# A hybrid DeltaNet kernel: the columns of its 16x16 blocks spread by VectorE instead of TensorE, and other PSUM banks for the second weight strip

## The chip, the cores and the metric

One core of a Trainium2 chip runs the kernel. The metric is the device time of one execution in microseconds (us). In the rows and in the text PE is TensorE's matrix products, PEld its weight loads, DVE is VectorE, ACT is ScalarE, POOL is GpSimd and SP is SyncE. SBUF is the on-chip memory with 128 partitions, PSUM the accumulation memory that PE writes, in 8 banks of 512 float32 a partition.

## The reference

One layer with two passes (128 context tokens and 512 latent tokens, 640 together) that share weights. The combined input projection `u = h @ w_in` feeds a gated DeltaNet with 8 heads, a neighbourhood attention and gates; a merge and a SwiGLU follow. The change touches one piece of the DeltaNet, the inverse of a unit lower triangular matrix for each head, direction and chunk of 64 tokens:

```python
kb = k * beta[..., None]
lmat = jnp.where(strict, jnp.einsum('nbhid,nbhjd->nbhij', kb, k) * decay, 0.0)
eye = jnp.eye(c, dtype=jnp.float32)
tinv = lax.linalg.triangular_solve(lmat + eye, jnp.broadcast_to(eye, lmat.shape),
                                   left_side=True, lower=True, unit_diagonal=True)
u = tinv @ (v * beta[..., None])
w = tinv @ (kb * jnp.exp(gc)[..., None])
```

Everything is float32. The large products are done on PE with each operand split into a rounded part and the small rest.

## The kernel before

The order of work is written out by hand, one program for each engine. Each engine counts its steps on a semaphore of its own (`pe_dn`, `act_dn`, `dve_dn`), every step has a name, and `wait(dve_dn, "lo 1")` waits until DVE has done the step of that name. Nothing is scheduled by a planner.

The eight heads of the DeltaNet are a loop written out: `head(0, "first")`, six times `head(h, "mid")`, `head(7, "last")`. While DVE and ACT work on the triangular inverse and the scan of a head, PE fills its time with the projection of later data. That filler is cut into strips of 128 output columns (`STRIPS`; in a middle head: q, extra strip 0, k, extra strip 1, v, z, extra strip 2). A strip is 8 blocks, one for each 128 rows of the weight, and a block is 6 matrix products of 320 columns, drawn as three pairs in the rows (`dense`, L1309). A strip needs the rounded half of its weights from ACT ("hi n", L2214) and the small half from DVE ("lo n", L2903), and collects in two neighbouring PSUM banks, which ACT copies out afterwards (`raw_out`, L2066 to L2068, and `extra_out`, L2171 or L2177). `before` says how many blocks stand ahead of each product of the inverse: 12 ahead of P4 in every head.

The inverse of a head is done for 10 matrices of 128x128 side by side (5 token tiles in 2 directions, `U` = 10), from small blocks to large:

1. "L" (L2909, DVE) makes the scaled matrices `LNT`. "L32" gathers their 32x32 diagonal blocks in one tile of 320 columns, two quarters of the partitions by DVE (L2913) and two by ACT (L2218).
2. "L own" and "L16" (L2919, L2921) pick from them the 16x16 diagonal blocks, 160 columns.
3. "L16 big", "L16 small" (L2924, L2926) split these into a rounded part and the rest. "V" (L2936, ten operations) multiplies each column of a block with a pattern that is one in a single row. "R" (L1548, PE, 8 products with a matrix of ones in its 16x16 blocks) sums over the 16 partitions of a block, so that each partition holds the whole columns of its block; the result lies in PSUM banks 5 to 7.
4. "X one" (L2938) sets the unit matrix. "lo 1" (L2903), "v rows" and "v ctx" (L2943, L2944) follow on DVE; the first is for the second strip, the others read what PE turned in "turn k v" (L1538).
5. Fifteen rounds of "term t" and "lane t" (L2956, L2958) eliminate one column each. Then "X3" (L2965) and its transposes (L2970).
6. "P4 wide" (L1554, PE, into PSUM bank 5) begins the next larger level; it waits for X3. The levels P4, Y4, P5, Y5, P6, Y6 follow, then the scan over the tiles.

On PE the order up to there is: 2 blocks of the first strip, "turn k v", its 6 other blocks, R, 12 blocks of the second and third strip, P4 wide. `sums_free` is the wait of a strip for its banks.

Of the kernel before, what the change touches and what calls it, by code (L numbers as in the profile page):

```python
# [14 lines left out]
P = 128  # L15
# [26 lines left out]
LE, GE, GT, LT, ID, ONE, SIXTEEN = range(7)  # L42
NSQ = 7
ROW_GROUP = 3
CELLS = 9 * 15 + 1
# [70 lines left out]
def pe_steps():  # L116
    names = ["turn k v", "R"]
# [48 lines left out]
def dve_steps():  # L166
    names = ["L", "L32", "L own", "L16", "L16 big", "L16 small", "V", "X one", "lo 1", "v rows", "v ctx"]
# [258 lines left out]
def build(nc, A):  # L426
    top = ExitStack()
    with top:
# [825 lines left out]
        def _(e):  # L1254
# [202 lines left out]
            def head(h, part):  # L1457
# [33 lines left out]
                def sums_free(kind):  # L1491
# [3 lines left out]
                    elif kind == "z":  # L1495
                        e.wait_ge(e_out, h * NE + NE_LAST)
                    elif kind == order[0]:
                        if part == "first":
                            e.wait_ge(gc_out, 1)
                    elif kind == order[2]:  # L1500
                        wait(act_dn, "kd")
                        wait(dve_dn, "v ctx")
                    else:
                        i = order.index(kind)
                        of = order[i - 2] if i == 3 else order[i - 1]
                        if isinstance(of, str):
                            e.wait_ge(raw[of], h + 2)
                        else:
                            e.wait_ge(e_out, h * NE + (of + 2))
# [521 lines left out]
        def _(e):  # L2031
# [64 lines left out]
            e.wait_ge(ld_ba, 16 * 8)  # L2096
# [599 lines left out]
        def _(e):  # L2696
# [88 lines left out]
            e.wait_ge(ld_ba, 16 * 8)  # L2785
            e.tensor_copy(sixteen[:, :], sq_c[:, SIXTEEN, :])
# [46 lines left out]
            e.wait_ge(ld_ba, 16 * 8)  # L2833
# [51 lines left out]
            def head(h, part):  # L2885
# [38 lines left out]
                done(e.tensor_copy(L16s_r[:, :, 0, :], exact), "L16 big")  # L2924
                wait(dve_dn, "L16 big")
                done(e.tensor_tensor(L16s_r[:, :, 1, :], exact, L16s_r[:, :, 0, :], ALU.subtract), "L16 small")  # L2926
                wait(dve_dn, "L16 small")
                if part == "first":
                    e.memset(V_r[:, :, :, CELLS - 1:CELLS].bitcast(F32), 0.0)
                for g in range(5):  # L2930
                    w = ROW_GROUP * (g + 1)
                    for d in range(2):
                        out = V_r[:, d, :, cells_at(g):cells_at(g) + ROW_GROUP * w].rearrange("p u (a b) -> p u a b", b=w)
                        own = L16s_r[:, d, :, :].rearrange("p s c -> p (s c)").rearrange("p (u c) -> p u c", c=16)[:, :, (w - 2, 15 - w)[d]:(w + 1, 18 - w)[d]]
                        row = ROW16[:, (0, 16 - w)[d]:(w, 16)[d]]
                        m = e.tensor_tensor(out, own.unsqueeze(3).to_broadcast([P, U, ROW_GROUP, w]), row.unsqueeze(1).unsqueeze(1).to_broadcast([P, U, ROW_GROUP, w]), ALU.mult)  # L2936
# [732 lines left out]
```

## Time and profile before

| | |
|---|---|
| median of 3 runs | 1313.63 us (1312.17 to 1313.82) |
| span of the profiled execution | 1309.2 us |
| its time beside the span | not recorded; the median is 4.4 us above the span |
| PE busy | 1294.1 us, 9878 products |
| PEld busy | 1222.2 us |
| DVE busy | 969.8 us, 2230 operations |
| ACT busy | 701.0 us |
| POOL busy | 172.9 us |
| chain that ended last | PE 93% of the span, DVE 3% |

The span runs from the first to the last instruction. A product is recorded with its whole latency, and the next one starts before it has ended: two 320-column products have a row of 0.46 us and follow each other every 0.29 us. So start times tell more than durations on PE. The heads take the stretch from about 72 to 680 us.

### The profile page before, as it was taken

The numbers are of one execution on the slowest core, as the hardware profiler recorded it, in microseconds if no ns is written. First come the engines' busy times: TensorE is split into PE (matmuls) and PEld (weight loads), VectorE is DVE, ScalarE is ACT, GpSimd is POOL, SyncE is SP. The second block draws the span as 40 slices with busy tenths as digits, with TensorE's granted clock in tenths as the row PEclk, the third lists the DMA queues.
The fourth block names the chain that finished last, engine by engine and source line by source line (L and its number), as shares of the span: only waits on it lengthen the run. The fifth ranks groups of instructions, "written<-read, shape, count | busy, mean of one in ns | idle before, by whom it ended". The sixth has DMA issues, their size and how long they took to land.

```text
span 1309.2 us, 26069 instructions
## 1 busy us (share of the span) xinstructions
PE 1294.1 (99%) x9878; PEld 1222.2 (93%) x9878; DVE 969.8 (74%) x2230; ACT 701.0 (54%) x1578; POOL 172.9 (13%) x161
## 2 busy tenths in 40 slices
PE   7999999999999999999999999999999999999998
PEld 5898999999999999999988889999999999999998
DVE  6676867667685867767447666768999698987995
ACT  4564745465464646455366664437564355634643
POOL 1002020202001020200202320000103300041022
PEclk9999999999999999999999999999999999999999
DMA  9743543433143333324426225421323323233223
GB/s 309 245 130 96 164 121 101 118 94 118 52 136 96 116 102 102 93 58 146 144 72 197 64 79 194 134 75 40 97 65 97 97 65 97 65 97 97 80 58 105
DMA packets 207861, 144.59 MB, mean 110 GB/s; under 512 B 9472, under 2 KB 197160, under 8 KB 207608
## 3 DMA queue, kind: packets, MB, share of 16 engines
q1 hardware_dynamic: 207447, 142.79, 36.7%
q8 instruction: 79, 1.29, 0.4%
q14 instruction: 47, 0.38, 0.1%
q10 hardware_dynamic: 288, 0.13, 0.0%
HBM read 126.73 MB, written 17.99 MB: 111 GB/s over the span
## 4 chain that ended last, share of the span: by engine, by line
PE 93%; DVE 3%; SPq 1%; issue 1%; DMA 1%; ACT 1%; DVEq 0%; ACTq 0%
PE ps L1309 32%; PE ps L1956 25%; PE ps L1699 7%; PE ps L1614 3%; PE ps L1840 2%; PE ps L1936 2%; PE ps L1554 2%; PE ps L1621 2%; PE ps L1283 1%; PE ps L1437 1%; PE ps L1633 1%; PE ps L1808 1%; PE ps L1794 1%; PE ps L1915 1%; PE ps L1692 1%; PE ps L1632 1%
## 5 line engine op out<-in xcount | busy, mean ns | idle before, releaser
L1309 PE MATMUL ps<-hT_r,WAH_r 128*128 128x320 f32 x624 | 154.6, 329 | 0.0
L1309 PE MATMUL ps<-xT_r,WAH_r 128*128 128x320 f32 x624 | 142.0, 309 | 0.0
L1956 PE MATMUL ps<-d_part_r,W_r 128*128 128x320 f32 x660 | 136.7, 310 | 1.1 <-DVE xT L3399 0.7
L1309 PE MATMUL ps<-hT_r,W_r 128*128 128x320 f32 x588 | 132.6, 308 | 0.0
L1956 PEld LDWEIGHTS ps<-d_part_r,W_r 128*128 128x128 f32 x660 | 107.6, 188 | 2.0 <-DVE xT L3399 1.3
L1309 PEld LDWEIGHTS ps<-hT_r,WAH_r 128*128 128x128 f32 x624 | 100.4, 189 | 9.2 <-issue 8.2
L1956 PE MATMUL ps<-t_big_r,W_r 128*128 128x320 f32 x380 | 107.6, 311 | 0.7 <-ACT naT L2575 0.4
L1309 PEld LDWEIGHTS ps<-xT_r,WAH_r 128*128 128x128 f32 x624 | 104.5, 188 | 0.0
L1956 PE MATMUL ps<-b_part,W_r 128*128 128x320 f32 x456 | 101.2, 309 | 0.0
L1309 PEld LDWEIGHTS ps<-hT_r,W_r 128*128 128x128 f32 x588 | 97.8, 188 | 0.1
L1956 PE MATMUL ps<-t_small_r,W_r 128*128 128x320 f32 x304 | 93.9, 309 | 0.0
L1309 PE MATMUL ps<-hT_r,naT_r 128*128 128x320 f32 x398 | 90.9, 309 | 0.5 <-DVE xT_r L2752 0.4
L3580 POOL TENSOR_TENSOR gm<-sqkq,dt 128x1280 f32<-128x1280 f32 x8 | 23.6, 2944 | 507.9 <-DVE Xc L2965 507.9
L1956 PEld LDWEIGHTS ps<-b_part,W_r 128*128 128x128 f32 x456 | 76.3, 188 | 0.0
L3634 POOL TENSOR_TENSOR oT<-oT 128x512 f32<-128x512 f32 (+1 forms) x12 | 19.9, 1662 | 408.7 <-PE ps L1956 280.1
L1956 PEld LDWEIGHTS ps<-t_big_r,W_r 128*128 128x128 f32 x380 | 69.0, 188 | 2.1 <-ACT naT L2575 1.5
L1309 PE MATMUL ps<-hT_r,WH_more 128*128 128x320 f32 x286 | 70.6, 328 | 0.1
L1309 PEld LDWEIGHTS ps<-hT_r,naT_r 128*128 128x128 f32 x398 | 66.3, 188 | 4.0 <-DVE xT_r L2752 3.1
L3399 DVE SCALAR_TENSOR_TENSOR xT<-ps,mods,xT 128x192 f32<-128x192 f32 (+2 forms) x132 | 51.1, 423 | 20.4 <-PE ps L1956 19.8
L2517 ACT ACTIVATE W_r<-oT 128x512 fp32r<-128x512 f32 (+1 forms) x101 | 61.0, 607 | 7.4 <-PE ps L1956 7.3
L1309 PE MATMUL ps<-xT_r,WH_more 128*128 128x320 f32 x286 | 65.0, 308 | 0.0
L1956 PEld LDWEIGHTS ps<-t_small_r,W_r 128*128 128x128 f32 x304 | 57.1, 188 | 0.0
(491 smaller groups left out, 3456.7 us busy)
## 6 DMA issues: line engine op xcount, KB each, us to landing
oT<-in_ffn_w SPq DMA_DIRECT2D x44, 512.0 KB, 5.1
W<-in_w_in SPq DMA_DIRECT2D x36, 512.0 KB, 4.4
WAH<-in_w_ada SPq DMA_DIRECT2D x16, 1024.0 KB, 6.1
naT<-in_w_in SPq DMA_DIRECT2D x24, 512.0 KB, 4.0
ext_dram<-naT SPq DMA_DIRECT2D x28, 320.0 KB, 4.0
oT<-in_ffn_w SPq DMA_DIRECT2D x32, 256.0 KB, 3.9
tA<-ext_dram SPq DMA_DIRECT2D x16, 320.0 KB, 3.7
GCB<-gc_dram SPq DMA_DIRECT2D x7, 640.0 KB, 4.5
```

The lines of the kernel that those rows point to most:

```text
L1309: m = e.matmul(ps[:, bank + b, 0:n], w[:, k, :], x[:, k, a:a + n], start=k == 0 and i == 0, stop=k == KD - 1 and i == 2, skip_group_check= ...
L1554: m = e.matmul(ps[g:g + 32, 5, r:r + P], one[:, u, :], other[:, u, :], start=True, stop=True, skip_group_check=True)
L1614: m = e.matmul(ps[:, 2 + d, w * P:(w + 1) * P], kq[:, tile[d], w, :], S[:, d, :], start=True, stop=True, skip_group_check=True)
L1621: m = e.matmul(ps[:, (4, 6)[d], 0:P], XT[:, u, :], rr[:, d, :] if s else vrow[:, CT, :], start=True, stop=True)
L1699: m = e.matmul(ps[:, bank + b, 0:n], w[:, k, :], x[:, k, a:a + n], start=k == 0 and i == 0, stop=k == k_n - 1 and i == 2, skip_group_check ...
L1840: m = e.matmul(ps[:, PB_BANKS[n % 3] + b, 0:c], w, x[:, a:a + c], start=k == 0 and i == 0, stop=k == KP - 1 and i == 2, skip_group_check=True)
L1936: m = e.matmul(ps[:, UP_BANKS[p][s] + b, 0:HT], w[i][:, k % 4, :], operand(xp, k, b), start=k == 0 and n == 0, stop=k == KD - 1 and n == 2 ...
L1956: m = e.matmul(ps[:, bank, 0:HT], w[i][:, k, :], x[i][:, k, :], start=start and k == 0 and j == 0, stop=k == half - 1 and j == 2, skip_gro ...
L2517: act_ff.done(e.activation(w_big[i][:, 0:tiles_half(p), :], raw_half(p, s, j), ACT.Copy), f"{o} {p}")
L3399: m = e.scalar_tensor_tensor(x, ps[:, bank, a - half * HT:a - half * HT + w], mods[:, 2 * g + s + 40, c:c + 1], x, ALU.mult, ALU.add)
L3580: pool_dn.done(e.tensor_tensor(typed(AT[:, :, :]), kqs[:, :, 1, :].unsqueeze(1).to_broadcast([P, 2, NT, P]), typed(dtm[:, :, :]), ALU.mult ...
L3634: pool_ff.done(e.tensor_tensor(s1, a21, a22, ALU.add), f"S1 {p}")
```

## The change

The 16x16 blocks are first transposed where they lie (one transpose of the 320 columns of `L32`), and the fifteen columns are then spread by DVE itself: a shuffle copies one of the 32 partitions of each quarter to all of a list, and for round t the list says partition n = 15 - t for the first 16 and 16 + n for the others. For the backward direction the block is first copied upside down ("L16 turned", one more shuffle), so that both directions use the same list. The result `all_rows` lies in SBUF. The two rounded parts, V, R, the 16x16 matrix of ones with its load, and one table entry go. "X one" moves ahead of the transpose.

As R no longer uses banks 5 to 7, the second strip of a head (`order[1]`) collects in banks 5 and 6 instead of 0 and 1. Its wait for the copy of the first strip becomes one for "kq", and P4 wide, which writes bank 5, gets a wait for the copy of the second strip (`taken_out(order[1])`); the fourth strip now waits for the copy of the first.

```diff
-    names = ["turn k v", "R"]
+    names = ["turn k v"]
...
-    names = ["L", "L32", "L own", "L16", "L16 big", "L16 small", "V", "X one", "lo 1", "v rows", "v ctx"]
+    names = ["L", "L32", "X one", "L32 turned", "L own", "L16", "L16 turned"] + [f"row {t}" for t in range(15)] + ["lo 1", "v rows", "v ctx"]
...
+        def row_at(t):
+
+            return U * sum(15 - i for i in range(t))
+
+        def row_mask(n):
+
+            return [n] * 16 + [16 + n] * 16
...
-                        bank = 2 if kind == order[2] else 0
+                        bank = {order[1]: 5, order[2]: 2}.get(kind, 0)
...
+                    elif kind == order[1]:
+                        wait(act_dn, "kq")
...
-                wait(act_dn, "kq")
-                wait(dve_dn, "V")
-                half = NT * CELLS
-                for lo, hi in ((0, 512), (512, half), (half, 1024), (1024, 2 * half)):
-                    for s in range(2):
-                        cells = V_r[:, lo // half, s * NT:(s + 1) * NT, :].rearrange("p u c -> p (u c)")[:, lo % half:hi - lo // half * half]
-                        m = e.matmul(ps[:, 5 + lo // 512, lo % 512:lo % 512 + hi - lo], sixteen[:, :], cells, start=s == 0, stop=s == 1, skip_group_check=True)
-                pe_dn.done(m, "R")
...
+                    if n == 4:
+                        taken_out(order[1])
...
+                done(e.transpose(Xc[:, :, :].rearrange("p u c -> p (u c)"), L32[:, :, :].rearrange("p u c -> p (u c)")), "L32 turned")
...
+                upside_down = list(range(15, -1, -1)) + list(range(31, 15, -1))
+                done(e.stream_shuffle(Yc[:, NT:U, 0:16], Yc[:, NT:U, 16:32], upside_down), "L16 turned")
+                wait(dve_dn, "L16 turned")
+                for t in range(15):
+                    n = 15 - t
+                    out = all_rows[:, row_at(t):row_at(t + 1)]
+                    done(e.stream_shuffle(both(out, 0, NT * n, [n, NT], [1, n]), both(L16r, 16, 32 * NT + t + 1, [32, NT], [1, n]), row_mask(n)), f"row {t}")
...
-                    weight = both(R, cells_at(g) + (n - w + 2) * w, CELLS * NT + cells_at(g) + (w - n) * (w + 1), [CELLS, NT], [1, n])
+                    weight = both(all_rows, row_at(t), row_at(t) + NT * n, [n, NT], [1, n])
```

How this moves instructions. On DVE, in a middle head, from the gathered blocks (`Pc`) to "lo 1" (L2903) the order before is:

```order
L2919 TENSOR_SCALAR Yc<-Pc,lv_c 128x10x16 [waits dve_dn,act_dn]
L2921 SCALAR_TENSOR_TENSOR P6c<-Pc,lv_c,Yc 128x160 [waits dve_dn]
L2924 CAST Pc_r<-P6c 128x2x80 [waits dve_dn]
L2926 TENSOR_TENSOR Pc_r<-P6c,Pc_r 128x2x80 [waits dve_dn]
L2936 TENSOR_TENSOR V_r<-Pc_r,lv_c 128x10x9 [waits dve_dn]
L2936 TENSOR_TENSOR V_r<-Pc_r,lv_c 128x10x9
L2936 TENSOR_TENSOR V_r<-Pc_r,lv_c 128x10x18 x2
L2936 TENSOR_TENSOR V_r<-Pc_r,lv_c 128x10x27 x2
L2936 TENSOR_TENSOR V_r<-Pc_r,lv_c 128x10x36 x2
L2936 TENSOR_TENSOR V_r<-Pc_r,lv_c 128x10x45 x2
L2938 COPY P6c<-lv_c 128x160
L2903 TENSOR_TENSOR naT_r<-naT,WAH_r 128x1024 [waits act_dn]
```

and after (the thirteen shuffles between the first row shuffle and the last are alike, with 140 down to 20 columns):

```order
L2915 COPY P6c<-lv_c 128x160
L2919 STREAM_TRANSPOSE Xc<-Pc 128x320 [waits dve_dn,act_dn]
L2921 TENSOR_SCALAR Yc<-Xc,lv_c 128x10x16 [waits dve_dn]
L2923 SCALAR_TENSOR_TENSOR Yc<-Xc,lv_c,Yc 128x10x16 [waits dve_dn]
L2926 STREAM_SHUFFLE Yc<-Yc 128x5x16 [waits dve_dn]
L2931 STREAM_SHUFFLE all_rows<-Yc 128x150 [waits dve_dn]
...
L2931 STREAM_SHUFFLE all_rows<-Yc 128x10
L2903 TENSOR_TENSOR naT_r<-naT,WAH_r 128x1024 [waits act_dn]
```

So 15 operations ahead of "lo 1" become 20, and "X one" (the copy of `lv_c`) now stands ahead of the wait for ACT.

On PE, in a middle head, from the last block of the first strip to the start of the second, before:

```order
L1309 MATMUL ps<-hT_r,W_r 128x320 x2
L1548 MATMUL ps<-V_r,sixteen 128x512 [waits dve_dn,act_dn]
L1548 MATMUL ps<-V_r,sixteen 128x512
L1548 MATMUL ps<-V_r,sixteen 128x168 x2
L1548 MATMUL ps<-V_r,sixteen 128x344 x2
L1548 MATMUL ps<-V_r,sixteen 128x336 x2
L1309 MATMUL ps<-hT_r,WAH_r 128x320 [waits dve_dn,raw_q]
L1309 MATMUL ps<-hT_r,WAH_r 128x320
```

and after, with the wait of P4 wide (L1553) 12 blocks further on:

```order
L1311 MATMUL ps<-hT_r,W_r 128x320 x2
L1311 MATMUL ps<-hT_r,WAH_r 128x320 [waits dve_dn,act_dn]
L1311 MATMUL ps<-hT_r,WAH_r 128x320
...
L1311 MATMUL ps<-hT_r,W_r 128x320 x2
L1553 MATMUL ps<-tri,Xc 32x128 [waits e_out,act_dn,dve_dn]
L1553 MATMUL ps<-tri,Xc 32x128 x9
```

The second strip follows the first directly. It waits for "lo 1" (`dve_dn`) as before, and for "kq" (`act_dn`) in place of the copy of strip q (`raw_q`). The wait `e_out` of P4 wide is the copy of the second strip.

## Rows read from the trace of the kernel before

**Rows 1.** The page: the span, and PE's busy time.
```profile
span 1309.2 us, 26069 instructions
PE 1294.1 (99%) x9878; PEld 1222.2 (93%) x9878; DVE 969.8 (74%) x2230; ACT 701.0 (54%) x1578; POOL 172.9 (13%) x161
```

**Rows 2.** Waits of PEld, 60 to 640 us: us in total, times, longest.
```profile
PEld ps L1554 <- DVE Xc L2965: 1.0, 5, 0.2
```

**Rows 3.** Timeline of PE, head 5: start, us, operation, count.
```profile
454.25 1.54 PE L1548 MATMUL ps<-V_r,sixteen 128*128 128x512 f32 x8
455.63 0.46 PE L1309 MATMUL ps<-hT_r,WH_more 128*128 128x320 f32 x2
...
465.89 0.46 PE L1309 MATMUL ps<-hT_r,W_r 128*128 128x320 f32 x2
466.28 0.74 PE L1554 MATMUL ps<-tri,Xc 128*32 128x128 f32 x18
```

**Rows 4.** Timeline of DVE, head 5; in brackets idle time before, and releaser.
```profile
449.11 0.30 DVE L2919 TENSOR_SCALAR Yc<-Pc,lv_c 128x160 f32<-128x160 f32 x1 [0.33 <-ACT Pc L2218]
...
449.87 0.24 DVE L2924 CAST Pc_r<-P6c 128x160 fp32r<-128x160 f32 x1
...
450.51 3.60 DVE L2936 TENSOR_TENSOR V_r<-Pc_r,lv_c 128x90 fp32r<-128x90 f32 x10
454.02 0.24 DVE L2938 COPY P6c<-lv_c 128x160 f32<-128x160 f32 x1
454.17 1.23 DVE L2903 TENSOR_TENSOR naT_r<-naT,WH_more 128x1024 fp32r<-128x1024 f32 x1
...
455.90 0.35 DVE L2944 TENSOR_SCALAR vrow<-ps,nrm 128x128 f32<-128x128 f32 x1
...
465.52 0.49 DVE L2965 TENSOR_TENSOR Xc<-P6c,lv_c 128x320 f32<-128x320 f32 x1
466.05 2.05 DVE L2970 STREAM_TRANSPOSE tri<-Xc 32x320 f32<-32x320 f32 x4
```

**Rows 5.** Timeline of ACT, head 5.
```profile
454.92 0.29 ACT L2068 ACTIVATE raws<-ps 128x128 f32<-128x128 f32 x1
...
457.40 2.69 ACT L2239 ACTIVATE kd<-ps,prm 128x128 f32<-128x128 f32 x10
...
462.88 0.77 ACT L2171 ACTIVATE naT<-ps 128x320 f32<-128x320 f32 x2 [1.48 <-PE ps L1309]
```

**Rows 6.** DVE's groups by shape, 60 to 640 us: busy us, mean ns, idle before.
```profile
L2970 DVE STREAM_TRANSPOSE tri<-Xc 32x320 f32<-32x320 f32 x64 | 32.2, 503 | 1.2
...
L2936 DVE TENSOR_TENSOR V_r<-Pc_r,lv_c 128x450 fp32r<-128x450 f32 x16 | 9.3, 624 | 0.0
...
L2936 DVE TENSOR_TENSOR V_r<-Pc_r,lv_c 128x90 fp32r<-128x90 f32 x16 | 3.3, 250 | 0.3
...
L2994 DVE STREAM_TRANSPOSE XT<-Yc 32x160 f32<-32x160 f32 x8 | 2.7, 340 | 0.1
...
L2958 DVE TENSOR_TENSOR P6c<-P6c 128x150 f32<-128x150 f32 x8 | 2.5, 315 | 0.3
...
L2956 DVE TENSOR_TENSOR P6c<-P6c,ps 128x150 f32<-128x150 f32 x8 | 2.4, 305 | 0.0
```

**Rows 7.** Timeline of DVE in the opening.
```profile
11.00 0.08 DVE L2717 DVE_READ_ACCUMULATOR2_ANT cols<- 128x1 f32 x1
11.12 0.29 DVE L2719 TENSOR_SCALAR rstd<-sq_c,cols 128x128 f32<-128x128 f32 x1
```

**Rows 8.** Timelines of head 0: DVE's X3 and PE's P4 wide.
```profile
96.80 0.49 DVE L2965 TENSOR_TENSOR Xc<-P6c,lv_c 128x320 f32<-128x320 f32 x1
...
97.81 0.74 PE L1554 MATMUL ps<-tri,Xc 128*32 128x128 f32 x18
```

**Rows 9.** Windows: us, busy (count) by engine, granted clock, DMA share, GB/s.
```profile
20.00:26.00 6.00, 4.75 (x37) 3.46 (x36) 5.09 (x11) 1.48 (x3) 0.00 (x0) 1.00 1.13 327
...
1305.00:1309.20 4.20, 0.00 (x0) 0.00 (x0) 0.21 (x2) 0.00 (x0) 0.00 (x0) 0.85 0.56 158
```

More of the change, by code:

```diff
@@ L41 @@
 LEVELS = (16,)
[L42 to L45, printed above, removed]
+LE, GE, GT, LT, ID, ONE = range(6)
+NSQ = 6
 PAIRS = GT
@@ L680, in build @@
         L32, Lown = Pc, Yc[:, :, 0:16]
-        L16s_r = Pc_r[:, :, :].rearrange("p u c -> p (u c)").rearrange("p (d s c) -> p d s c", d=2, s=2)
+        L16r = Yc[:, :, :].rearrange("p u c -> p (u c)")
         lanes = P6c[:, :, :].rearrange("p t c -> p (t c)")
-        L16, X16, X16n = lanes[:, 0:16 * U], lanes[:, 16 * U:32 * U], lanes[:, 0:15 * U]
+        X16, X16n = lanes[:, 16 * U:32 * U], lanes[:, 0:15 * U]
         S = sb("S", [P, 2, P], dn)
@@ L1504, in sums_free, with taken_out @@
                         i = order.index(kind)
[L1505 to L1509, printed above, removed]
+                        taken_out(order[0] if i == 3 else order[i - 1])
+                def taken_out(of):
+                    if isinstance(of, str):
+                        e.wait_ge(raw[of], h + 2)
+                    else:
+                        e.wait_ge(e_out, h * NE + (of + 2))
                 def filler(queue, n):
@@ L2095, in _ @@
             round_h(7)
-            e.wait_ge(ld_ba, 16 * 8)
+            e.wait_ge(ld_ba, 16 * 7)
             e.activation(alog[:, :], alog[:, :], ACT.Exp).then_inc(ba_act, 1)
@@ L2251, in strip_out @@
                     kind = STRIPS[part][1 + n]
-                    bank = 2 if n == 1 else 0
+                    bank = (5, 2, 0)[n]
                     if kind == "k":
@@ L2914, in head @@
                 done(m, "L32")
+                done(e.tensor_copy(X16.rearrange("p (u c) -> p u c", u=U), ROW16.unsqueeze(1).to_broadcast([P, U, 16])), "X one")
                 wait(act_dn, "L32")
                 wait(dve_dn, "L32")
-                L16c = L16.rearrange("p (u c) -> p u c", u=U)
-                done(e.tensor_scalar(Lown, L32[:, :, 0:16], OWN16[:, 0:1], None, ALU.mult), "L own")
+                done(e.transpose(Xc[:, :, :].rearrange("p u c -> p (u c)"), L32[:, :, :].rearrange("p u c -> p (u c)")), "L32 turned")
@@ L2920, in head @@
+                wait(dve_dn, "L32 turned")
+                done(e.tensor_scalar(Lown, Xc[:, :, 0:16], OWN16[:, 0:1], None, ALU.mult), "L own")
                 wait(dve_dn, "L own")
-                done(e.scalar_tensor_tensor(L16c, L32[:, :, 16:32], OWN16[:, 1:2], Lown, ALU.mult, ALU.add), "L16")
+                done(e.scalar_tensor_tensor(Yc[:, :, 16:32], Xc[:, :, 16:32], OWN16[:, 1:2], Lown, ALU.mult, ALU.add), "L16")
                 wait(dve_dn, "L16")
-                exact = L16.rearrange("p (d c) -> p d c", d=2)
@@ L2924, in head @@
[L2924 to L2936, printed above, removed]
@@ L2944, in head @@
                 done(e.tensor_scalar(vrow[:, CT, :], ps[:, 4, P:2 * P], nrm[:, 0, CT:CT + 1], None, ALU.mult), "v ctx")
-                wait(pe_dn, "R")
-                R = ps[:, 5:8, :].rearrange("p a c -> p (a c)")[:, 0:CELLS * U]
                 for t in range(15):
                     n = 15 - t
-                    g = (n - 1) // ROW_GROUP
-                    w = ROW_GROUP * (g + 1)
-                    wait(dve_dn, f"lane {t - 1}" if t else "X one")
+                    wait(dve_dn, f"lane {t - 1}" if t else "row 14")
                     column = both(X16, n, 16 * NT + t, [16, NT], [0, n])
-                    weight = both(R, cells_at(g) + (n - w + 2) * w, CELLS * NT + cells_at(g) + (w - n) * (w + 1), [CELLS, NT], [1, n])
+                    weight = both(all_rows, row_at(t), row_at(t) + NT * n, [n, NT], [1, n])
                     others = both(X16, 0, 16 * NT + t + 1, [16, NT], [1, n])
```

17 lines of the change are left out of this document (6 added, 11 removed).

## The prediction, made before the changed kernel ran

> **What bounds the kernel now.** I read the page first. TensorE (PE) is busy for 1294.1 of 1309.2 us [rows 1], so time can only be won by giving it less to do, and anything that makes it wait is paid in full. Next the waits of its weight loads, in the stretch of the eight heads: at the line that issues the products of the triangular inverse it waited five times for Xc (X3), 1.0 us together [rows 2]. So PE loses next to nothing there, but it has no reserve either. Then the timelines of PE, VectorE (DVE) and ScalarE (ACT) in head 5, where the change sits. What has to be seen there is that both engines arrive together, twice:
>
> - DVE finishes V at about 454.1 (the 10 operations that start at 450.51, 3.60 us) and PE starts R at 454.25. R and its gap take until 455.63, when PE goes on with strip 0. That strip needs "lo 1", the DVE operation that starts at 454.17 and ends at 455.40 [rows 3, 4].
> - PE then does 12 blocks of strip and is free at 466.2 (last pair 465.89, one pair each 0.29). DVE finishes X3 at 465.52 + 0.49 = 466.01. P4 wide starts at 466.28 [rows 3, 4].
>
> R therefore fills just the time in which PE would otherwise wait for "lo 1". It is PE work on the path, but the path beside it is DVE's, from L to X3, and it is as long.
>
> **The change part by part.**
>
> *R goes from PE.* 8 matrix products a head, from 454.25 to 455.63 with the start of what follows: 1.38 us, in 8 heads 11.0 us [rows 3]. That would be the whole gain if DVE kept up. The filler stays as it was: 6 blocks before the place of R, 12 behind it.
>
> *DVE, from the first operation behind the wait for ACT to the start of "lo 1".* Before: 454.17 - 449.11 = 5.06 us [rows 4]. It held L own, L16, its two rounded parts, ten operations of V and "X one". After it holds:
>
> - the transpose of L32, 320 elements a lane. The same operation on 32 partitions with 320 elements takes 0.503 us [rows 6]; all partitions work side by side, so 0.50, and 0.04 for the wait of the next: 0.54.
> - L own and L16 on the same sizes: from the start of the first to the start of what follows, 449.87 - 449.11 = 0.76.
> - "X one" (0.24) stands ahead of the wait for ACT, where DVE idled 0.33 [rows 4]: nothing.
> - "L16 turned", a shuffle of 80 elements, and 15 row shuffles of 150, 140, ... 10 elements, 1200 together.
>
> *The price of a shuffle* is not in this trace. Everything streams at one element per 1.04 ns: V with 450 elements takes 624 ns and with 90 takes 250, transposes with 320 and 160 take 503 and 340 [rows 6]. So 1200 elements are 1.25 us in any case, and what counts is the fixed part, 15 times.
>
> - From below: like V, whose next operation starts before the last has ended. Ten of them with 2700 elements (2.81 us) take 3.51 us from 450.51 to "X one", 0.07 fixed each. Then the rows are 1.25 + 15 x 0.07 = 2.30, "L16 turned" 0.26, and the stretch 0.54 + 0.76 + 0.26 + 2.30 = 3.86, which is 1.20 less than 5.06.
> - Every shuffle has its own list of lanes, another one than the shuffle before it, which has to be in the engine before the data run. If that costs a small operation without a stream, the nearest row is the read of the accumulator: it starts at 11.00 and the next operation at 11.12, so 0.12 [rows 7]. Rows: 1.25 + 15 x 0.19 = 4.10; "L16 turned" 0.40; stretch 5.80, that is 0.74 more than 5.06.
> - From above: nothing overlaps, as with the four transposes X3 to XT3 and their like (503 ns long, four in 2.05 us, so 0.18 fixed each), and the list is paid as well. 1.25 + 15 x 0.30 = 5.75, "L16 turned" 0.41, stretch 7.46: 2.40 more.
> - Like the transposes but with the list for nothing: 1.25 + 15 x 0.18 = 3.95, stretch 5.54: 0.48 more.
>
> I take 5.80, which is also near the fourth. The break-even lies at a fixed part of 0.145 us per shuffle.
>
> The Trainium skill speaks to both halves of this. The page "Vector Engine (DVE) Microarchitecture Reference", section "The reshape front-end and per-opcode configuration", speaks against the change: the lanes of a shuffle come from a mask register that a separate instruction loads, and there is one such register. No run here shows it yet. The first page's tier table gives about 2400 ns for a shuffle where a tensor-tensor takes 2293 ns, 0.11 more; an estimate from it is 1.25 + 15 x 0.18 = 3.95 for the rows, 0.6 more in the stretch.
>
> *The terms behind it* read the weights from SBUF instead of PSUM. A term with a PSUM operand takes 305 ns, the add on SBUF alone with as many elements 315 [rows 6]: at most 15 x 0.01; I count 0.06. The rest from "lo 1" to X3 is the same operations in the same order. Together X3 comes 0.74 + 0.06 = 0.80 us later.
>
> *PE, step by step.* Strip 0 could start at 454.2 now. It must wait for "lo 1", at 455.40 + 0.74 = 456.14: a wait of about 2 us where R was. Behind it in PE's queue are the 12 blocks (10.55 us), done at 466.8; X3 comes at 466.81 and P4 wide starts at 467.08 instead of 466.28. All that follows in the head, DVE's and ACT's part too, hangs on P4 wide and moves with it, and the next head starts with "turn o" of this one.
>
> *The new banks.* Strip 0 (the second of a head) goes to banks 5 and 6, which R no longer needs, so it doesn't wait until ACT has read strip q from bank 0. ACT has done that by 454.92 + 0.29 = 455.2, ahead of "lo 1" at 456.14, so the banks win nothing. P4 wide writes bank 5 and must now wait for ACT's copy of strip 0: that strip ends 8 blocks of 0.88 after its start, at 463.2, and ACT needs 0.2 to see it and 0.77 for the copy: 464.1, 3 us ahead of P4 wide. Before, the copy started at 462.88, behind a strip that ended at 462.7, so ACT was free by then [rows 5]. Cost nothing. kd waits for "v ctx": before at 455.90 + 0.35, now 457.0, and ACT starts kd at 457.40 [rows 4, 5]: hidden, with 0.4 to spare; beyond that the third strip (banks 2 and 3), at 463.2, would still not wait for kd, which ends at 460.1.
>
> *The opening* loses one 64 KB load and one DVE copy in front of the heads; PE is not waiting for these. Nothing.
>
> *Sum.* 8 x 0.80 = 6.4 us. In head 0 PE starts P4 wide 1.01 us after X3's start (97.81 - 96.80) and in head 5 0.76 (466.28 - 465.52), so head 0 has 0.25 to give [rows 8]. +6.15 us on a span of 1309.2. The median of the runs shown is 1313.63, 4.4 above the span; I add the sum to the median: 1319.8 us.
>
> **The rivals.**
>
> *The shuffles overlap like V.* Stretch 3.86, 1.20 less, term +0.06: 1.14 x 8 = 9.1 less, 1304.5 us. PE then waits 0.1 for "lo 1". For it: all start on partition 0 and none waits for another. Against it: the list of lanes. It becomes faster than before as soon as the fixed part is under 0.145 us, and measurably so (over 2.6 us in 8 heads) under 0.12. Chance 0.22.
>
> *It comes out even.* Fixed part 0.12 to 0.165, a list that hides partly behind the shuffle before it: 1311 to 1316.2, centre 1313.6. Chance 0.15.
>
> *Each shuffle pays for its list and its drain.* Fixed part over 0.24: from 0.80 to 2.40 a head more, centre 1.9 x 8 = 15, 1329 us, up to 1333. For it: all that differs in kind on DVE in this trace doesn't overlap. Chance 0.18.
>
> *The clock.* PE will stand for 2 us in each head. In this trace the granted clock stayed at 1.00 (2.4 GHz) from 20 to 26 us, where PE stood for 1.25 of 6 us, and it was 0.85 in the last 4.2 us, where PE had nothing at all [rows 9]. I leave it at 1.00. Were it at 1.2 GHz for 5 us behind each wait, work of 2.5 us would take 5: 2.5 us a head, 20 us. I count it to the case above.
>
> **How the numbers follow.** Forecast (fixed part 0.165 to 0.24) 0.45, even 0.15, overlap 0.22, dear 0.18. A measurement of this kernel tells 0.2% (2.6 us) from no change. Faster 0.22, same 0.15, slower 0.63. The range leaves out about 1 in 10 on each side: 1306 (fixed part about 0.09) to 1328 (0.27). The forecast's own range is 1316.2 to 1324.
>
> **What would show it.** In the profile after: the number and pitch of the shuffles, and whether their lists appear as operations of their own; "lo 1" starting 5.8 us behind the transpose; a PE wait of about 2 us for "lo 1" where R was, and one of 0.2 to 0.3 for X3; ACT's copy of strip 0 done 3 us before P4 wide; X3 of head 5 lying 372.5 us behind that of head 0 (5 heads of 0.80 less what head 0 gives, 0.25) instead of 465.52 - 96.80 = 368.7. The prediction is wrong if the rows take under 3.6 us, or if PE waits at P4 wide for ACT.

## The result, and the profile after

The changed kernel takes 1302.77 us (median of 4 runs, 1302.37 to 1303.26) beside 1312.90 for the kernel before in the same session: a ratio of 0.9928, interval 0.9914 to 0.9942, about 9.4 us faster (the two medians, of four runs each, lie 10.1 apart). I had forecast 1319.8 with a range from 1306 to 1328. It is faster where I said slower, and it lies outside the range. The rival "the shuffles overlap like V", at 1304.5 us, is the one that happened, though a part of why its number fits is luck: it needs the new banks, which the prediction held to be worth nothing.

The page of the changed kernel, its answer to [rows 1]:
```profile
span 1300.6 us, 26090 instructions
PE 1284.3 (99%) x9814; PEld 1212.4 (93%) x9814; DVE 962.6 (74%) x2396; ACT 701.2 (54%) x1578; POOL 172.8 (13%) x161
```
The span is 8.6 us shorter. PE has 64 matrix products less (8 heads of 8) and 9.8 us less to do. DVE has 166 instructions more and is nevertheless busy for 7 us less.

DVE of the changed kernel in head 5, its timeline from the wait for ACT on (start, us, operation, count), the answer to [rows 4]:
```profile
444.16 0.51 DVE L2919 STREAM_TRANSPOSE Xc<-Pc 128x320 f32<-128x320 f32 x1
444.71 0.30 DVE L2921 TENSOR_SCALAR Yc<-Xc,lv_c 128x160 f32<-128x160 f32 x1
...
445.48 0.24 DVE L2926 STREAM_SHUFFLE Yc<-Yc 128x80 f32<-128x80 f32 x1
445.76 0.01 DVE L2931 LOAD_MASK_SELECT all_rows<-Yc  x1
445.76 0.32 DVE L2931 STREAM_SHUFFLE all_rows<-Yc 128x150 f32<-128x150 f32 x1
...
445.99 0.32 DVE L2931 STREAM_SHUFFLE all_rows<-Yc 128x140 f32<-128x140 f32 x1
...
448.03 0.17 DVE L2931 STREAM_SHUFFLE all_rows<-Yc 128x10 f32<-128x10 f32 x1
448.12 1.22 DVE L2903 TENSOR_TENSOR naT_r<-naT,WH_more 128x1024 fp32r<-128x1024 f32 x1
...
459.53 0.49 DVE L2954 TENSOR_TENSOR Xc<-P6c,lv_c 128x320 f32<-128x320 f32 x1
```
A row shuffle of 150 elements is 0.32 us long, but the next starts 0.23 after it, so they overlap. Each list of lanes shows as a record of its own, about 0.01 us long, that starts together with its shuffle. The 15 rows take 448.12 - 445.76 = 2.36 us. The 1200 elements stream in 1.25 of these, so the fixed part is 1.11 / 15 = 0.074 us per shuffle, each with a list of its own. V, which loads no list, has 0.07. The stretch from the transpose to "lo 1" is 448.12 - 444.16 = 3.96 us, where before it was 5.06.

The same operations as groups by shape, 60 to 640 us (busy us, mean ns of one, idle before), beside [rows 6]:
```profile
L2919 DVE STREAM_TRANSPOSE Xc<-Pc 128x320 f32<-128x320 f32 x8 | 4.1, 511 | 0.4
L2931 DVE STREAM_SHUFFLE all_rows<-Yc 128x150 f32<-128x150 f32 x8 | 2.6, 324 | 0.0
L2945 DVE TENSOR_TENSOR P6c<-P6c,all_rows 128x150 f32<-128x150 f32 x8 | 2.4, 304 | 0.0
L2931 DVE LOAD_MASK_SELECT all_rows<-Yc x120 | 1.6, 14 | 0.3
L2931 DVE STREAM_SHUFFLE all_rows<-Yc 128x10 f32<-128x10 f32 x8 | 1.3, 169 | 0.0
```

PE of the changed kernel in head 5, and below it ACT there, the answers to [rows 3] and [rows 5]:
```profile
448.93 0.46 PE L1311 MATMUL ps<-hT_r,W_r 128*128 128x320 f32 x2
449.48 0.54 PE L1311 MATMUL ps<-hT_r,WH_more 128*128 128x320 f32 x2
...
459.82 0.46 PE L1311 MATMUL ps<-hT_r,W_r 128*128 128x320 f32 x2
460.21 0.74 PE L1553 MATMUL ps<-tri,Xc 128*32 128x128 f32 x18
```
```profile
449.96 0.28 ACT L2069 ACTIVATE raws<-ps 128x128 f32<-128x128 f32 x1
...
456.79 0.77 ACT L2172 ACTIVATE naT<-ps 128x320 f32<-128x320 f32 x2 [0.34 <-PE ps L1311]
```
Where R was there is now almost nothing (L1311 is the line of the strips): the pair at 448.93 occupies PE for 0.29, until 449.22, and strip 0 starts at 449.48, 0.14 behind the end of "lo 1". So of the 1.38 us that R took, 0.26 became a wait, and some 1.1 a head is won. The row of ACT at 449.96 is the end of its copy of strip q out of bank 0: that is done at 450.24, when strip 0 has long started in its new banks. X3 of all heads says the same. First the kernel before, then the one after (shortest/median/longest ns, first to last start):
```profile
L2965 DVE TENSOR_TENSOR Xc<-P6c,lv_c x8: 491/493/494, 96.8 to 615.6; 128x320 f32<-128x320 f32 x8
```
```profile
L2954 DVE TENSOR_TENSOR Xc<-P6c,lv_c x8: 492/492/493, 96.3 to 607.4; 128x320 f32<-128x320 f32 x8
```
That is 518.8 / 7 = 74.11 us from head to head on average before and 511.1 / 7 = 73.01 now. Seven intervals save 1.10 each, 7.7 together. The first interval is shorter than the others in every kernel (68.5 us before, 67.5 after); the six behind it are 75.0 to 75.1 before and 73.9 to 74.0 after.

Head 0 saves only 0.47: P4 wide starts there at 97.34, before at 97.81 [rows 8]. DVE of the changed kernel in head 0, and below it PE:
```profile
92.93 1.23 DVE L2903 TENSOR_TENSOR naT_r<-naT,WH_more 128x1024 fp32r<-128x1024 f32 x1 [0.73 <-ACT WH_more L2215]
```
```profile
93.04 0.54 PE L1485 MATMUL ps<-hT_r,WH_more 128*128 128x320 f32 x2 [0.30 <-ACT WH_more L2215]
...
94.21 0.56 PE L1485 MATMUL ps<-hT_r,naT_r 128*128 128x320 f32 x2 [0.35 <-DVE naT_r L2903]
97.34 0.74 PE L1553 MATMUL ps<-tri,Xc 128*32 128x128 f32 x18
```
Here both engines arrive early at weights whose rounded half ACT has not finished ("hi 2"), so the wait of DVE and PE (0.73, and 0.30 + 0.35) takes most of the gain. Part of the 0.47 lies ahead of the changed operations: DVE comes to the first operation behind its wait for ACT at 80.16 in the changed kernel and at 80.39 before. In the profiled executions below it comes there as late as 82.51 (e6), so two tenths in head 0 say little. 7.7 + 0.5 is 8.2, and the span is 8.6 shorter.

### The profile page after: what moved, and what is told of

The parts are those of the page before. It is cut to its first block, busy times and chain, and to the rows that moved or that the text cites. A ratio compares the mean times of both kernels' runs of the same rounds, so it can differ in the third digit from the quotient of the medians.

```text
span 1300.6 us, 26090 instructions
## 1 busy us (share of the span) xinstructions
PE 1284.3 (99%) x9814; PEld 1212.4 (93%) x9814; DVE 962.6 (74%) x2396; ACT 701.2 (54%) x1578; POOL 172.8 (13%) x161
## 4 chain that ended last, share of the span: by engine, by line
PE 92%; DVE 3%; SPq 2%; ACT 1%; issue 1%; DMA 1%; DVEq 0%; ACTq 0%
PE ps L1311 32%; PE ps L1957 25%; PE ps L1700 7%; PE ps L1615 3%; PE ps L1841 2%; PE ps L1937 2%; PE ps L1553 2%; PE ps L1622 2%; SPq L931 2%; PE ps L1439 1%; PE ps L1634 1%; PE ps L1809 1%; PE ps L1285 1%; PE ps L1795 1%; PE ps L1916 1%; PE ps L1693 1%
## 5 line engine op out<-in xcount | busy, mean ns | idle before, releaser
L1311 PE MATMUL ps<-hT_r,WAH_r 128*128 128x320 f32 x624 | 154.9, 329 | 0.5
L1311 PE MATMUL ps<-xT_r,WAH_r 128*128 128x320 f32 x624 | 142.0, 309 | 0.0
L1311 PE MATMUL ps<-hT_r,W_r 128*128 128x320 f32 x588 | 132.6, 308 | 0.0
L1311 PEld LDWEIGHTS ps<-hT_r,WAH_r 128*128 128x128 f32 x624 | 100.3, 189 | 10.8 <-issue 9.8
L1311 PEld LDWEIGHTS ps<-xT_r,WAH_r 128*128 128x128 f32 x624 | 104.5, 188 | 0.0
L1311 PEld LDWEIGHTS ps<-hT_r,W_r 128*128 128x128 f32 x588 | 97.9, 188 | 0.1
L1311 PE MATMUL ps<-hT_r,naT_r 128*128 128x320 f32 x398 | 90.9, 309 | 0.5 <-DVE xT_r L2753 0.4
L1311 PE MATMUL ps<-hT_r,WH_more 128*128 128x320 f32 x286 | 70.8, 329 | 0.3
L1311 PEld LDWEIGHTS ps<-hT_r,naT_r 128*128 128x128 f32 x398 | 66.2, 188 | 4.0 <-DVE xT_r L2753 3.1
L1311 PE MATMUL ps<-xT_r,WH_more 128*128 128x320 f32 x286 | 64.9, 308 | 0.0
```

The source lines that it names most:

```text
L1311: m = e.matmul(ps[:, bank + b, 0:n], w[:, k, :], x[:, k, a:a + n], start=k == 0 and i == 0, stop=k == KD - 1 and i == 2, skip_group_check= ...
```

## The experiments

Two theories stood after the comparison. **Theory A**: two paths of equal length bound each head, DVE's from L to X3 and PE's own work, and the second strip's bank is a third condition on PE; all must become shorter together before anything is won. **Theory B**, the rival: the gain is one of the edits alone, PE's missing 8 products (11.0 us), the banks, or DVE's shorter stretch. A third question was what a shuffle costs, and on what its fixed part rests. Times are compared by the ratio to the kernel before, run on the same chip; "us" behind a ratio is that ratio on about 1312. In the edits `...` stands for lines or arguments that are not shown.

**R left out alone (e1_no_r), on the kernel before.**
```
-    names = ["turn k v", "R"]
+    names = ["turn k v"]
...
-                        m = e.matmul(ps[:, 5 + lo // 512, ...], sixteen[:, :], cells, ...)
-                pe_dn.done(m, "R")
...
-                R = ps[:, 5:8, :].rearrange("p a c -> p (a c)")[:, 0:CELLS * U]
+                R = V_r[:, :, :, :].bitcast(F32).rearrange("p d u c -> p (d u c)")
```

> The kernel before with R alone left out: no products on PE, the weights of the 15 terms are read from V in SBUF (so the result is not the reference's). V, its wait and all other DVE work stay. Theory A (DVE's path from L to X3 sets the heads, and R filled PE's wait for lo 1): PE stands about 1.1 us for lo 1 in every head, P4 wide starts where it did, the time is 1312.5 us, within 1.5 of before. Theory B (R was PE work on the path, and taking it from PE is what made the change faster): 8 x 1.38 = 11 us less, 1302 us.

Measured: ratio 1.0005 (0.9995 to 1.0015), no gain at all. DVE, then PE, in head 5 of this kernel:
```profile
454.27 1.21 DVE L2896 TENSOR_TENSOR naT_r<-naT,WH_more 128x1024 fp32r<-128x1024 f32 x1
...
465.70 0.49 DVE L2957 TENSOR_TENSOR Xc<-P6c,lv_c 128x320 f32<-128x320 f32 x1
```
```profile
455.63 0.53 PE L1309 MATMUL ps<-hT_r,WH_more 128*128 128x320 f32 x2 [1.20 <-DVE naT_r L2896]
...
466.36 0.74 PE L1547 MATMUL ps<-tri,Xc 128*32 128x128 f32 x18
```
PE stands for 1.20 us where R was and starts strip 0 at 455.63, as in [rows 3]. What PE saves it gives back as a wait for "lo 1": X3 to X3 in the six later intervals is 75.0 to 75.1 us, as before. PE is busy for 1284.4 us here, 9.7 less than before, so "time can only be won by giving it less to do" is not enough. R alone is not the gain, and the prediction's reading of the first of its two meeting points is confirmed.

**R left out, and the changed kernel's banks (e9_no_r_banks).** The same edit with
```
-                        bank = 2 if kind == order[2] else 0
+                        bank = {order[1]: 5, order[2]: 2}.get(kind, 0)
...
+                    elif kind == order[1]:
+                        wait(act_dn, "kq")
...
+                    if n == 4:
+                        taken_out(order[1])
...
-                    bank = 2 if n == 1 else 0
+                    bank = (5, 2, 0)[n]
```

> The kernel before with R left out (the weights of the terms are read from V, so the result is not the reference's) and with the changed kernel's banks: the second strip in banks 5 and 6. V and all other DVE work stay as before. Theory A (both of PE's waits, for lo 1 and for X3, are set by DVE here; the banks only count where DVE is early): 1312.5 us, as without R in the old banks. Rival (R and the banks together are the gain, whatever DVE does): 1303 us.

Measured: 1.0000 (0.9990 to 1.0009). Waits of PE in the eight heads (us in total, times, longest), a row that the kernel before doesn't have:
```profile
PE ps L1309 <- DVE naT_r L2903: 8.4, 7, 1.2
```
With DVE's long stretch the banks win nothing either: "lo 1" is later than ACT's copy.

**The changed kernel with the second strip in the old banks (e4_bank0).**
```
-                        bank = {order[1]: 5, order[2]: 2}.get(kind, 0)
+                        bank = 2 if kind == order[2] else 0
...
-                    elif kind == order[1]:
-                        wait(act_dn, "kq")
...
+                wait(act_dn, "kq")
...
-                    if n == 4:
-                        taken_out(order[1])
...
-                    bank = (5, 2, 0)[n]
+                    bank = (0, 2, 0)[n]
```

> The changed kernel with the second strip back in banks 0 and 1, behind the copy of the first, as before the change. Theory A: in head 5 ACT's copy of strip q runs from 449.42 to 450.24, so the second strip starts at 450.3 instead of 449.48, its 12 blocks end at 460.85, and P4 wide starts 0.7 us later: 6 middle heads and some of the other two, 4 to 6 us more, 1307 to 1309 us. Rival (the recorded working: banks win nothing, because lo 1 is later than the copy): 1302.8 us.

Measured: 0.9986 (0.9977 to 0.9995), 1309.95 us. Short shuffles and no R, yet only 2 of the 9 us. DVE, ACT and PE of this kernel in head 5:
```profile
453.74 1.23 DVE L2900 TENSOR_TENSOR naT_r<-naT,WH_more 128x1024 fp32r<-128x1024 f32 x1
...
465.15 0.49 DVE L2951 TENSOR_TENSOR Xc<-P6c,lv_c 128x320 f32<-128x320 f32 x1
```
```profile
455.58 0.29 ACT L2066 ACTIVATE raws<-ps 128x128 f32<-128x128 f32 x1
```
```profile
455.97 0.53 PE L1311 MATMUL ps<-hT_r,WH_more 128*128 128x320 f32 x2 [0.97 <-ACT raws L2066]
...
466.69 0.74 PE L1552 MATMUL ps<-tri,Xc 128*32 128x128 f32 x18
```
"lo 1" ends at 454.97, but PE must let ACT read strip q out of bank 0 until 455.87. It starts at 455.97 after a wait of 0.97, and now P4 wide comes 1.05 behind the end of X3 (466.69 against 465.64), where in the changed kernel it is 0.19 (460.21 against 460.02). That is 0.86, and it is 0.8 to 0.9 in all heads but the first, where it is 0.05: 6.0 us in seven heads. The medians, 1309.95 and 1302.77, differ by 7.2. So the banks, worth nothing by themselves, are worth 6 to 7 us once "lo 1" is early. I had expected 4 to 6.

**The changed kernel with 8 products of R's sizes put back on PE (e8_dummy_r).** They go into bank 7, and nothing reads them.
```
+                wait(act_dn, "kq")
+                for n in (512, 512, 168, 168, 344, 344, 336, 336):
+                    e.matmul(ps[:, 7, 0:n], h_small[:, 0, 0:P], h_big[:, 1, 0:n], start=True, stop=True, ...)
```

> The changed kernel with 8 products of R's sizes put back on PE where R was (on other operands, into bank 7, and nobody reads them). Theory A: PE is free 1.38 us later, at 450.6 in head 5 instead of 449.22, and starts the second strip 1.1 us later than with lo 1 alone; P4 wide follows 1.0 us later, 8 us more, 1310 to 1312 us: nearly the time of before, so the shuffles alone bring 1 to 2 us, as R's removal alone brings none. Rival (DVE's path alone sets the heads): 1302.8 us.

Measured: 0.9984 (0.9975 to 0.9993), 1309.91 us. DVE, then PE, in head 5:
```profile
463.94 0.49 DVE L2958 TENSOR_TENSOR Xc<-P6c,lv_c 128x320 f32<-128x320 f32 x1
```
```profile
453.64 1.47 PE L1551 MATMUL ps<-hT_r,xT_r 128*128 128x512 f32 x8
454.95 0.46 PE L1311 MATMUL ps<-hT_r,WH_more 128*128 128x320 f32 x2
...
465.60 0.74 PE L1557 MATMUL ps<-tri,Xc 128*32 128x128 f32 x18
```
Now DVE is done at 464.43 and waits: P4 wide follows 1.17 later, 0.98 more than in the changed kernel. It is 0.9 to 1.0 more in all heads but the first, where it is 0.16: 7.0 us together (the medians differ by 7.1). DVE's shorter stretch without PE's shorter work wins 2 us. Theory A holds against each form of Theory B:

| kernel | DVE's stretch | R's work on PE | banks | ratio to before | us |
|---|---|---|---|---|---|
| e1_no_r | long | no | old | 1.0005 | +0.7 |
| e9_no_r_banks | long | no | new | 1.0000 | 0.0 |
| e8_dummy_r | short | yes | new | 0.9984 | -2.1 |
| e4_bank0 | short | no | old | 0.9986 | -1.8 |
| changed kernel | short | no | new | 0.9928 | -9.4 |

Most of the 2 us of e8 and e4 can be found in the traces. Before, PE ends the first strip 0.29 behind the start of its last pair, at 454.17, and starts the second at 455.63, 1.46 later, since R began another 0.08 later:
```profile
453.88 0.46 PE L1309 MATMUL ps<-hT_r,W_r 128*128 128x320 f32 x2
```
In e8 this takes 1.31 (453.64 to 454.95), in e4 the pause and a slow first pair behind it take 1.21 together. The six later intervals from X3 to X3 are 0.16 (e8) and 0.26 (e4) shorter than before, 0.9 and 1.5 us in all. The first interval, head 0 to head 1, is another 0.9 and 1.0 shorter (67.65 and 67.52 us for 68.51), as in the changed kernel (67.48), but not in e1 and e9 (68.56). So there DVE's shorter stretch counts without the other two; why there and not in the later heads stays open. None of it is the 1.0 us of waits for X3 in [rows 2]: those are waits of the weight loads, and PE itself has the same 0.1 us gap ahead of P4 wide in e8, where X3 was ready 1.17 before.

**Each row shuffle done twice (e2_twice),** the first time into a tile that nobody reads.
```
-                    done(e.stream_shuffle(both(out, ...), both(L16r, ...), row_mask(n)), f"row {t}")
+                    for to in (again[:, row_at(t):row_at(t + 1)], out):
+                        m = e.stream_shuffle(both(to, ...), both(L16r, ...), row_mask(n))
+                    done(m, f"row {t}")
```

> The changed kernel with each of the 15 row shuffles issued twice (the first copy goes to an unused tile). Theory A: the shuffles are on the path, 15 more cost 2.36 us a head as the first 15 did (445.76 to 448.12), 18.9 us in 8 heads: 1321.7 us. Theory B (PE is the bound once R is gone, DVE has room): clearly less, under 10 us more.

Measured: 1.0129 (1.0114 to 1.0144), 1328.69 us, 7 more than expected. The changed kernel's ratio is 0.0201 lower, which is 26 us. DVE in head 5 (the first row shuffle, the last, "lo 1"), then PE, then two windows of that place and one of head 4 (length; busy us of PE, its weight loads, DVE, ACT, POOL; granted clock, DMA share, GB/s):
```profile
461.29 0.33 DVE L2932 STREAM_SHUFFLE under_vrow<-Yc 128x150 f32<-128x150 f32 x1
...
465.93 0.17 DVE L2932 STREAM_SHUFFLE all_rows<-Yc 128x10 f32<-128x10 f32 x1
466.01 1.22 DVE L2903 TENSOR_TENSOR naT_r<-naT,WH_more 128x1024 fp32r<-128x1024 f32 x1
```
```profile
467.38 0.53 PE L1311 MATMUL ps<-hT_r,WH_more 128*128 128x320 f32 x2 [2.47 <-DVE naT_r L2903]
```
```profile
467.50:470.00 2.50, 2.50 (x12) 2.50 (x13) 2.33 (x8) 2.25 (x10) 0.00 (x0) 0.59 0.25 74
470.00:473.00 3.00, 3.00 (x18) 3.00 (x18) 2.73 (x10) 2.15 (x5) 0.00 (x0) 0.78 0.00 0
...
391.40:394.00 2.60, 2.60 (x20) 2.60 (x19) 2.39 (x9) 2.34 (x10) 0.00 (x0) 1.00 0.13 37
```
30 shuffles from 461.29 to 466.01 are 4.72 us. Their 2400 elements take 2.50, so the fixed part is 2.22 / 30 = 0.074 once more. Two equal lists in a row cost as much as two different ones. Each of the 30 shuffles still loads its list here, so this run doesn't tell what the load costs; that it adds nothing that can be seen rests on the 0.074 beside V's 0.07 without any list. The added 2.36 us appear in full as PE's wait, 2.47 in its row (from the pair before, which occupies PE until 464.75, to 467.38 it is 2.63, for 0.26 in the changed kernel), and as 2.36 x 8 = 19 us. The other 7 us are the clock: behind this wait the granted clock is 0.59 and then 0.78 over the next 5.5 us. Not every head has it: head 4 has a wait of 2.49 us, and behind it the clock stays at 1.00. Some heads are 76.3 us long, which is the 73.94 of that stretch in the changed kernel plus 2.36, and others 77.8.

**Each row shuffle cut at partition 64 (e3_halves),** so that neighbours begin on partition 0 and 64 in turn.
```
-                    done(e.stream_shuffle(both(out, ...), both(L16r, ...), row_mask(n)), f"row {t}")
+                    for p in (0, 64):
+                        m = e.stream_shuffle(both(out[p:p + 64], ...), both(L16r[p:p + 64], ...), row_mask(n))
+                    done(m, f"row {t}")
```

> The changed kernel with each row shuffle cut in two, partitions 0 to 63 and 64 to 127: also 30 shuffles with the sizes of the run with two of each, but every one starts at another partition than the one ahead. If it is the start partition that decides whether neighbouring DVE operations overlap, the fixed part is 0.18 instead of 0.074 us: 30 x 0.18 + 2 x 1.25 = 7.9 us for the rows against 2.36, 5.5 more a head, 44 us in 8: 1347 us. If shuffles overlap wherever they start, it is as the run with two of each: 1321.7 us.

Measured: 1.0421 (1.0406 to 1.0437), 1367.02 us, 64 above the changed kernel and 20 above what I expected. DVE in head 5, then PE, then two windows with the columns as above:
```profile
485.67 0.32 DVE L2932 STREAM_SHUFFLE all_rows<-Yc 64x150 f32<-64x150 f32 x1
485.90 0.00 DVE L2932 LOAD_MASK_SELECT all_rows<-Yc  x1
486.01 0.33 DVE L2932 STREAM_SHUFFLE all_rows<-Yc 64x150 f32<-64x150 f32 x1
...
493.78 1.23 DVE L2903 TENSOR_TENSOR naT_r<-naT,WH_more 128x1024 fp32r<-128x1024 f32 x1
```
```profile
495.16 0.87 PE L1311 MATMUL ps<-hT_r,WH_more 128*128 128x320 f32 x2 [5.86 <-DVE naT_r L2903]
```
```profile
490.00:495.00 5.00, 0.00 (x0) 0.00 (x0) 4.51 (x34) 2.30 (x6) 0.00 (x0) 0.82 0.38 107
495.00:500.00 5.00, 4.84 (x18) 4.88 (x19) 4.55 (x17) 3.97 (x11) 0.00 (x0) 0.50 0.00 0
```
The list of the second shuffle starts at 485.90, but the shuffle itself only at 486.01, when the one before it has ended. 30 shuffles take 8.11 us, a fixed part of (8.11 - 2.50) / 30 = 0.187. That is what four transposes on four quadrants pay in [rows 4, 6], and it is the price that I had forecast, for another reason. So it does not belong to the kind of operation. The trace agrees (0.187 us here, 0.074 on one starting partition), but these shuffles and the transposes are also narrower, 64 and 32 partitions for 128, and no run has narrow ones that all start on partition 0. PE stands for 5.86 us, and the clock behind it is 0.50: 5.75 us more in the rows are 46 us in 8 heads, and the rest of the 64 is the clock, which my expectation had left out: the nine pairs behind the wait take 495.16 to 500.08, 4.9 us, where nine pairs at 0.29 take 2.6, so 2.3 a head and 18 in eight.

**What bounds the changed kernel now.** Four kernels ask it. e5_thirteen lets PE do 13 blocks ahead of P4 wide in place of 12; e7_early puts "lo 1" between the 8th and the 9th row shuffle; e6_thirteen_early does both; e10_one_row leaves out 14 of the 15 row shuffles (their weights are zero instead), some 2.1 us of DVE's stretch.
```
-                    "first": (12, 0, 3, 1, ...
-                    "mid": (12, 2, 2, ...
+                    "first": (13, 0, 2, 1, ...
+                    "mid": (13, 1, 2, ...
...
```
```
+                    if t == 7:
+                        small("1")
```
```
+                    if t:
+                        dve_dn.leave_out(f"row {t}")
+                        continue
+                    if part == "first":
+                        e.memset(all_rows[:, row_at(1):], 0.0)
```

> The changed kernel with 13 blocks of strip ahead of P4 wide instead of 12, and one less behind it. Theory A: PE then isn't standing for X3 any more (0.1 us a head), the wait of 0.26 us for lo 1 stays: 0.8 us less, 1302.0 us, at the edge of what can be measured. Rival: the block is missed behind P4 wide and PE waits there for ACT: up to 0.5 us a head more, 1306 us.

> The changed kernel with lo 1 behind the eighth row shuffle instead of the fifteenth, all else as it is. DVE does the same work up to X3. Theory A (X3 ends the wait, whatever PE wins at the second strip): 1302.8 us, no change. Rival (lo 1 is what sets the heads): 0.26 us a head less, 1300.7 us.

> The changed kernel with both: lo 1 behind the eighth row shuffle instead of the fifteenth, and 13 blocks ahead of P4 wide. Theory A: neither lo 1 nor X3 is waited for, 0.36 us a head less, 2.9 us: 1300 us. Rival (PE was at its floor already): 1302.8 us.

> The changed kernel with 14 of the 15 row shuffles left out (the other weights are zero, set once in head 0 at about 1 us, so the result is not the reference's): DVE's path is 2.1 us a head shorter. Theory A: the changed kernel has PE at its floor but for 0.36 us a head, so no more than 3 us come of it: 1300 to 1301 us. Rival (DVE's path still sets the heads in full): 8 x 2.1 = 17 us less, 1286 us.

Measured, as ratio to before: e5 0.9935 (0.9923 to 0.9946), e7 0.9930 (0.9917 to 0.9943), e6 0.9927 (0.9915 to 0.9939), e10 0.9923 (0.9907 to 0.9940). None can be told from the changed kernel's 0.9928, so e6, where I had expected 1300 us, missed. The traces tell more than the times. From X3 to X3 the six later intervals are 73.9 to 74.0 us in the changed kernel and in e5, 73.8 in e7, and 73.6 to 73.8 in e10, 73.6 in e6. X3, the last pair and P4 wide of head 5 in e10:
```profile
458.07 0.49 DVE L2959 TENSOR_TENSOR Xc<-P6c,lv_c 128x320 f32<-128x320 f32 x1
```
```profile
458.89 0.46 PE L1311 MATMUL ps<-hT_r,W_r 128*128 128x320 f32 x2
459.27 0.74 PE L1553 MATMUL ps<-tri,Xc 128*32 128x128 f32 x18
```
Even with 2.1 us off DVE's path a head gets only 0.33 shorter: that is PE's 0.26 before strip 0 and the 0.08 by which the first pair behind the wait is slow (449.48 to 449.85). The 0.1 before P4 wide is no wait for X3, since PE has it here too (459.18 to 459.27), where X3 ended 0.71 earlier; my expectations for e5 and e6 had taken it for one. In e7, where "lo 1" comes early and X3 does not, P4 wide follows the end of X3 by only 0.06, so there X3 does hold PE and the gain stops at 0.14 a head. So what bounds the changed kernel is "lo 1" first, with X3 only 0.13 from holding PE too, and then PE's own work; from DVE no more than 0.33 a head, 2 to 3 us, is to be had, and a gain of that size lies within the intervals of these ratios. In the profiled execution of e6 it is given back by head 0, whose X3 comes 2.4 us later. e6 has the lowest median of the versions that leave nothing out, 1302.45, but it is no measurable gain.

## Why the prediction was wrong

**Right: what bounds a head.** "Both engines arrive together, twice" holds at "lo 1": e1 and e9 show that R off PE without a shorter DVE stretch wins nothing. At P4 wide it holds less exactly. X3 ended 0.27 ahead of P4 wide, where e7 shows that 0.06 is enough, so X3 came first by some 0.2. The sign of the change did hang on DVE's stretch.

**The step that failed: "The price of a shuffle".** I took 0.19 us as the fixed part of a shuffle and it is 0.074, which is V's 0.07, the lower bound that I had named. The error was in the choice of the nearest row. I priced the list of lanes by the read of the accumulator [rows 7], a small operation that the next one waits out. The list is not like it: 14 ns long, starting with its own shuffle while the one before still runs (e3 shows it starting 0.11 us before its shuffle, which was held by something else). The Trainium skill, "Vector Engine (DVE) Microarchitecture Reference", section "The reshape front-end and per-opcode configuration", says that a separate instruction loads the mask and that there is one register. The trace agrees with the separate instruction (120 records in 8 heads), but the one register delays nothing that can be seen (0.074 beside V's 0.07). The row that did bear on it was V: the same engine, the same starting partition, 10 operations in a row. That I gave 0.45 to 0.165 to 0.24 and 0.22 to the overlap weighed an unmeasured cost more than a measured likeness. The stretch came out at 3.96 for the lower bound's 3.86 (transpose 0.55, L own and L16 0.77, "L16 turned" 0.28, rows 2.36), against 5.80. That is 1.84 a head, 14.7 of the 17 us between forecast and result.

**"It must wait about 2 us for lo 1": wrong with it.** The wait is 0.26.

**"The banks win nothing": wrong, because it hung on the first step.** With "lo 1" at 456.14 it would have been right, and it is right in e9. With "lo 1" ending at 449.34 in head 5 it is not: ACT has read strip q only at 450.24, and strip 0 would start after that. By e4 this is worth 6 to 7 us of the 9.4. The overlap rival at 1304.5 gave the banks no word, although its 1.14 a head needs them. In the old banks its sum would have missed the time by these 6 to 7 us: it came out near because the kernel has the new banks, which the prediction priced at nothing, and that is luck.

**The bounds of the range.** They don't follow from my own sum. 16 shuffles in each of 8 heads are 128, so 1306 belongs to a fixed part of about 0.08, not 0.09. The forecast's own range of 0.165 to 0.24 ends near 1326, not at 1324. With the measured stretch of 3.96 the same sum gives 1305.3, which is 2.5 above the result.

**Right in size.** The terms from SBUF: +0.06 predicted, and X3 lies 459.53 - 448.12 = 11.41 behind "lo 1", before 465.52 - 454.17 = 11.35. ACT's copy of strip 0 ends at 457.56, 2.65 ahead of P4 wide, forecast 3. P4 wide starts 0.19 behind X3's end, before 0.27, forecast 0.27.

**Head 0.** I had it give 0.25 back; it gains 0.6 less than the others, because ACT's "hi 2" is late there. X3 of head 5 lies 363.2 behind that of head 0, not 372.5.

**The clock.** I left it at 1.00 behind a wait of 2 us and counted 20 us if it fell; the 5 us at the lower clock in that figure came from no row. In the changed kernel no such wait arose, and the question didn't come up. e2 made the wait of 2.47 us, and there the clock did fall in some heads, for 7 us in all. Had the fixed part been 0.19, my sum might well have been short by something of this kind; no run made that wait of 2 us.

## What to carry to other kernels

Where two engines reach a point together, price a change by both paths and by every condition on the point (data, engine, bank), and don't price its edits one by one: here R's removal alone was worth nothing, any two of the three parts 0 to 2 us, and all together 9.4. Price an operation that the trace doesn't show by the operation that is most like it in engine, starting partition and position in a row of its kind, and not by one that merely is as small. And when a rival has other times, go through the terms that were set to nothing again with those times, since a cover that holds in one case is gone in the other.

## What the hardware showed

- A shuffle of n elements a lane starts the next operation n x 1.04 ns + 0.074 us after itself when both start on partition 0 and cover 128 partitions, whether its list of lanes is a new one or the same again (changed kernel, e2). For shuffles of 64 partitions that start on 0 and 64 in turn it is n x 1.04 ns + 0.187 us (e3). The 1.04 ns are those of [rows 6].
- A transpose of 128x320 takes 511 ns, that of 32x320 takes 503 [rows 6]: the number of partitions hardly counts for this size.
- The granted clock fell from 1.00 to 0.59 and 0.78 behind a wait of PE of 2.47 us in head 5, and stayed at 1.00 behind one of 2.49 us in head 4 (e2). Behind one of 5.86 us it was 0.50, the lower level of 1.2 GHz, for the next 5 us (e3). Waits of 1.20 us, once a head, left the kernel's mean granted clock at 1.0 and 0.999 (e1, e9).
